# Reordering the score levels of a chunked recurrence so that products of 64 weight columns follow one another

## The chip, the cores and the metric

The kernel runs on one core of a Trainium2 chip. The metric is device time in microseconds (us), the median of a few executions: 2794.36 us for the kernel before, from three runs between 2793.24 and 2797.0 us.

## What is computed

One layer of a streaming encoder over 2048 positions of width 1024: a normalised input is projected and split among three mixers, a gated short convolution, an HGRN2 recurrence with a decay per channel, and a gated DeltaNet recurrence. Their outputs are gated, summed and projected back. The change touches the scores of the HGRN2 recurrence alone. In the reference, cut to them, with `g` the running sum of the logarithms of the decays:

```python
diff = gc[..., :, None, :] - gc[..., None, :, :]
decay = masked_exp(diff, causal)
scores = jnp.einsum('bhtk,bhtsk,bhsk->bhts', qc, decay, kc)
o = jnp.einsum('bhts,bhsv->bhtv', scores, vc) + ...
```

A score at (t, s) weighs query t with key s through a decay between the two positions that differs from channel to channel.

## The kernel before, in words

The program has a projection, the two recurrences (`recur`) and a merge. `recur` goes through 16 windows of 128 positions, w = 0 to 15, and handles both recurrences in each: 8 heads of the DeltaNet ("c") and 4 of HGRN2 (the "other" recurrence). Every engine has its instructions in an order written out by hand (the loops `for w in range(win)` of each engine's block), and semaphores tie the engines together. TensorE works off its list in that order, so a product that waits holds up all that stand behind it.

**The score levels.** The 128x128 score matrix of a head is made in seven levels, l = 0 to 6. Level l fills the blocks of b = 2^l rows next to the diagonal blocks of that size: for each pair of neighbouring blocks, keys on the left and queries on the right are scaled by exponentials of the decays' differences to the border between them, and multiplied. Of one level, GpSimd takes the differences (`differences`, L1690), ScalarE the exponentials (`level_exp`, L2074), VectorE scales keys and queries (`level_kq`, L2299, the operation on L2306), TensorE multiplies (`scores`, L1841), and VectorE puts the blocks into the score matrix A (`level_pred`, L2308). Buffers and semaphore counts go by place in the order; before the change place l does level l. Semaphores: `scores` at place l waits for `level_kq` at place l, `level_kq` at place l+2 for `scores` at place l, and `level_pred` at place l for `scores` at place l.

The levels have three forms of products. Levels 1 to 4 (L1865) have 128 columns of weights and 64 moving columns; their blocks are put into A by one predicated copy (L2320). Level 5 (L1861) has 64 weight columns; it is put into A by two plain copies (L2315, L2316). Level 6 (L1858) has 64 weight columns too, and one plain copy (L2312). Each has one product for each of the 4 heads, and each product shows in the trace as two MATMUL records, so a level has 8 records.

**What stands around them.** The other recurrence inverts a triangular matrix of each head, by 16x16 blocks first and then by doubling to 32, 64 and 128. On TensorE, doubling level l is `level_w` and then `level_z`, each of 8 heads, 16 records. Those of level 4 and `level_w` of level 5 (L1887, L1909) have 128 weight columns; `level_z` of level 5 (L1906), `level_w` of level 6 (L1885) and `level_z` of level 6 (L1903) have 64. The order on TensorE from there on is:

```
level_w(5)  scores(1)  level_z(5)  scores(2)  level_w(6)  scores(3)  level_z(6)  scores(4)
products_e  scores(5)  products_o(0)  scores(6)  products_o(1)  products_ds ... norms
```

`products_e` (L1920), `products_o` (L1936, L1937) and `products_ds` (L1949) have 128 weight columns. `norms` (L1778) of the window after next closes the window; ScalarE's key norms follow it, then ScalarE's exponential of level 0, which the first VectorE operation of the next window awaits.

VectorE's order in the same stretch: `level_pred(1)`, `level_64` (two transposes L2338 that `level_w(6)` awaits, four copies L2342), `level_kq(3)`, `level_pred(2)`, `unit_diagonal` (the memset of X on L2260, which waits for a DMA that brings X), `level_kq(4)`, three rows of `substitute` (six operations, L2272 and L2275), `level_pred(3)`, `level_128` (two copies L2347 into R, which `products_e` awaits), `level_kq(5)`, `level_pred(4)`, `substitute`, `level_kq(6)`, `level_pred(5)`, `substitute`, `level_pred(6)`, `substitute`. X belongs to the next window; the last window has no `unit_diagonal` and no `substitute`.

Below, wide means 128 weight columns and narrow means 64.

Of the kernel before, what the change touches and what calls it, by code (L numbers as in the profile page):

```python
# [18 lines left out]
I32 = mybir.dt.int32  # L19
ALU = mybir.AluOpType  # L20
ACT = mybir.ActivationFunctionType

P = 128
LEVELS = P.bit_length() - 1
# [58 lines left out]
def free_ap(ap, offset, dims):  # L83

    return bass.AP(ap.tensor, ap.offset + offset, [list(ap.ap[0])] + [list(x) for x in dims])
# [417 lines left out]
P1, P2, P3, P4, P5, P6, P7 = range(7)  # L503
BASE = 4
SUB = 1 << BASE


def whole_blocks(d, heads):
# [4 lines left out]
def diagonal_blocks(d, heads):  # L513

    return bass.AP(d.tensor, d.offset, [[SUB * P + SUB, heads * P // SUB], [P, SUB], [1, SUB]])


def project(nc, dm, io, keep, front, h_dram, s_dram, y_dram, g_dram):
# [78 lines left out]
    with ExitStack() as c:  # L597
# [20 lines left out]
        four = lambda t, g: t[:, 4 * g:4 * g + 4, :]  # L618
        inverse = free_ap(E[0][0:V * P // SUB, 0, :], 0, [[SUB, SUB], [1, SUB]])
        own_sems = []  # L620

        def sem(n):
            own_sems.append(nc.alloc_semaphore("p_" + n))
            return own_sems[-1]
# [15 lines left out]
        ak_out, x_in, x_set, x_banked, x_step, xi_made, xi_out = (sem(n) for n in ("ak_out", "x_in", "x_set", "x_banked", "x_step", "xi_made", "xi_out"))  # L640
        x_steps = 2 * (SUB - 2)
        zeroed, step, masks_set, masks_cut = sem("zeroed"), sem("step"), sem("masks_set"), sem("masks_cut")
# [63 lines left out]
        with nc.Block() as block:  # L706
# [240 lines left out]
            def _(act):  # L947
# [133 lines left out]
                def first_inverses():  # L1081
                    act.wait_ge(x_step, x_steps)
                    fn(begun["XI"][:], inverse, ACT.Copy).then_inc(xi_made, 1)
                    fn(begun["XT"][:], free_ap(inverse, 0, [[1, SUB], [SUB, SUB]]), ACT.Copy).then_inc(xi_made, 1)

# [79 lines left out]
            def _(dve):  # L1165
# [257 lines left out]
                def first_unit_diagonal():  # L1423
                    dve.wait_ge(x_in, 16)
                    nc.vector.memset(free_ap(begun["X"][:], 0, [[SUB + 1, SUB]]), 1.0).then_inc(x_set, 1)

                def first_substitution():
                    dve.wait_ge(x_banked, 1)
                    for j in range(SUB - 2, 0, -1):
                        at, n = 2 * (SUB - 2 - j), SUB - 1 - j  # L1430
# [72 lines left out]
def recur(nc, dm, io, keep, front, lead, s_dram, y_dram):  # L1503
# [16 lines left out]
    with ExitStack() as c:  # L1520
        sb = lambda n, s, d=F32: c.enter_context(nc.sbuf_tensor(n, s, d))
        masks = {**keep["masks"], **front["masks"]}
# [17 lines left out]
        dx, hx, kql = sb("dx", [P, 2, HOP]), sb("hx", [P, 2, HOP]), sb("kql", [P, 2, HOP])  # L1540
        hx_inv = sb("hx_inv", [P, HOP])
        egh, qe, ke, A = sb("egh", [P, H, P]), sb("qe", [P, HOP]), sb("ke", [P, H, P]), sb("A", [P, H, P])
# [4 lines left out]
        sems, per = {}, {}  # L1547
# [23 lines left out]
        def wait(engine, w, name, k):  # L1571

            if w * per[name] + k > 0:
                engine.wait_ge(sems[name], w * per[name] + k)
# [5 lines left out]
        growth = lambda l: flat(exp_bank[l]) if l in exp_bank else hx[:, l % 2, :]  # L1580
# [8 lines left out]
        with nc.Block() as block:  # L1589
# [76 lines left out]
            def _(pool):  # L1666
                tt = nc.gpsimd.tensor_tensor
# [20 lines left out]
                    tt(dec[:], dec[:], db[:], ALU.mult).then_inc(sems["dm_ready"], 1)  # L1688

                def differences(w, l):  # L1690
                    u, b = w % 2, 1 << l
                    if l == 0:
                        pool.wait_ge(h_in[u], 16 * (w // 2) + 16)
                    wait(pool, w, "h_exp", l - 1)
                    if l < LEVELS:
                        halves = [[2 * b, HOP // (2 * b)], [1, b]]
                        left, right = (free_ap(hin[:, u, NG, :], at, halves) for at in (0, b))
                        mid = free_ap(hin[:, u, NG, :], b - 1, [[2 * b, HOP // (2 * b)], [0, b]])
                        tt(free_ap(dx[:, l % 2, :], 0, halves), left, mid, ALU.subtract)  # L1699
                        tt(free_ap(dx[:, l % 2, :], b, halves), mid, right, ALU.subtract).then_inc(sems["dx_ready"], 1)  # L1700
                    else:
                        end = free_ap(hin[:, u, NG, :], last, [[P, H], [0, P]])
                        tt(dx[:, l % 2, :].rearrange("p (h n) -> p h n", n=P), hin[:, u, NG:NG + H, :], end, ALU.subtract).then_inc(sems["dx_ready"], 1)
# [23 lines left out]

                begun_before(pool, "la_ready", "db_ready", "dm_ready", "qg_ready", "qe_ready")
                differences(0, 0)
                differences(0, 1)  # L1730
                pool.wait_ge(split, 2)
                log_decays(1)
# [30 lines left out]
            def _(pe):  # L1763
# [77 lines left out]
                def scores(w, l):  # L1841
                    if l == 0:
                        wait(pe, w, "h_kq", 2)
                        wait(pe, w - 1, "sqh_ready", 1)
                        wait(pe, w - 1, "t1h_ready", 1)
                    else:
                        wait(pe, w, "h_kq", l + 2)
                        if l == 1:
                            wait(pe, w - 1, "y_h", 1)
                        else:  # L1850
                            wait(pe, w, "h_pred", l - 1)
                    for h in range(H):
                        cut = slice(h * P, (h + 1) * P)
                        a, b = (kql[:, 0, cut], kql[:, 1, cut]) if l == 0 else (kql[:, l % 2, cut], kql[:, l % 2, cut])
                        if l == 0:
                            x = mm(HB[0][:, h, :], a, b, start=True, stop=True)
                        elif l == LEVELS - 1:
                            x = mm(HB[l % 2][0:P // 2, h, 0:P // 2], a[:, 0:P // 2], b[:, P // 2:P], start=True, stop=True)  # L1858
                        elif l == LEVELS - 2:
                            blocks = lambda at: kql[:, l % 2, at + h * P // 2:at + (h + 1) * P // 2]  # L1860
                            x = mm(HB[l % 2][0:P // 2, h, 0:P // 2], blocks(0), blocks(HOP // 2), start=True, stop=True)  # L1861
                        else:

                            n = 1 << l
                            x = mm(HB[l % 2][:, h, 0:P // 2].rearrange("p (a b) -> p a b", b=n), a,  # L1865
                                   free_ap(kql[:, l % 2, :], h * P + n, [[2 * n, P // (2 * n)], [1, n]]), start=True, stop=True)
                    x.then_inc(sems["m_hs"], 1)
# [124 lines left out]
                turn_k(0)  # L1992
                turn_hv(0)
                scores(0, 0)
                decays_between(1)
                scores(0, 1)
                decays_from_start(1)
                products_kq(1)
                scores(0, 2)
                for w in range(win):  # L2000
                    v = w + 1
# [218 lines left out]
            def _(dve):  # L2220
                tt, ts, stt, pred = nc.vector.tensor_tensor, nc.vector.tensor_scalar, nc.vector.scalar_tensor_tensor, nc.vector.copy_predicated
# [75 lines left out]
                    tt(A[:], HB[0][:], free_ap(pairs, 0, [[0, H], [1, P]]), ALU.mult).then_inc(sems["h_pred"], 1)  # L2297

                def level_kq(w, l):  # L2299
                    b = 1 << l  # L2300
                    wait(dve, w, "h_exp", l + 1)
                    wait(dve, w, "m_hs", max(1, l - 1))
                    kq = free_ap(hin[:, w % 2, KH, :], 0, [[2 * b, HOP // (2 * b)], [HOP + b, 2], [1, b]])
                    shape = lambda t: t.rearrange("p (n a b) -> p n a b", a=2, b=b)
                    apart = lambda t: t.rearrange("p (a n b) -> p n a b", a=2, b=b)
                    tt((apart if l == LEVELS - 2 else shape)(kql[:, l % 2, :]), kq, shape(growth(l)), ALU.mult).then_inc(sems["h_kq"], 1)  # L2306

                def level_pred(w, l):  # L2308
                    wait(dve, w, "h_pred", l)
                    wait(dve, w, "m_hs", l + 1)  # L2310
                    if l == LEVELS - 1:
                        nc.vector.tensor_copy(A[0:P // 2, :, P // 2:P], HB[l % 2][0:P // 2, :, 0:P // 2]).then_inc(sems["h_pred"], 1)  # L2312
                    elif l == LEVELS - 2:
                        n = 1 << l
                        nc.vector.tensor_copy(A[0:n, :, n:2 * n], HB[l % 2][0:n, :, 0:n])  # L2315
                        nc.vector.tensor_copy(A[2 * n:3 * n, :, 3 * n:P], HB[l % 2][n:2 * n, :, n:2 * n]).then_inc(sems["h_pred"], 1)  # L2316
                    else:
                        n = 1 << l
                        blocks = lambda at, step, heads: free_ap(at, 0, [[heads, H], [step, P // (2 * n)], [1, n]])
                        pred(blocks(A[:, 0, n:P], 2 * n, P), blocks(masks["upper"][:, l, n:P], 2 * n, 0).bitcast(I32),  # L2320
                             blocks(HB[l % 2][:, 0, :], n, P)).then_inc(sems["h_pred"], 1)

                def level_32(w):
# [79 lines left out]
                nc.vector.memset(SH[:], 0.0).then_inc(zeroed, 1)  # L2403
                keys(1)
                level_kq(0, 1)
                dve.wait_ge(pairs_set, 1)
                pair_scores(0)
# [474 lines left out]
```

## Time and profile before

| | |
|---|---|
| median of three runs | 2794.36 us (2793.24 to 2797.0) |
| profiled execution, span from the first to the last instruction | 2792.7 us |
| its own time | not listed apart from the span; the median lies 1.7 us above the span |
| mean granted TensorE clock over the span | 0.988 |
| the 16 windows of the recurrence | about 1640 to 2247 us of the span |

A row of a timeline gives the start and the length of a group of like instructions, both in us, the engine (PE is TensorE, DVE is VectorE, ACT is ScalarE, POOL is GpSimd), the line of the kernel, the operation, the tiles it writes and reads, the shape (for a product rows*columns of the weights, then the moving operand), the count, and in brackets the idle time before it with what ended it. Matmuls are pipelined, and their ends are modelled: the distance from one start to the next tells what a product costs. b_h is the bank of the scores, b_g that of the inversion, kql the scaled keys and queries, A the score matrix.

### The profile page before, as it was taken

What the parts mean: (1) busy time and instruction counts of PE and PEld (TensorE: products, weight loads), DVE (VectorE), ACT (ScalarE), POOL (GpSimd) and SP (SyncE); (2) the same over time, 40 slices, a digit from 0 to 9 for tenths busy, and PEclk for the clock granted to TensorE, in tenths of its full rate; (3) what the DMA queues carried; (4) which work ended last, traced back from release to release, by engine and by line L of the source; (5) the groups of instructions that cost most, each with busy time, mean ns of one, the idle gap of its engine ahead of it and who ended that gap; (6) DMA issues with size and microseconds to landing.
All of it is one profiled execution on the core that took longest, in us unless ns stands there. A gap on an engine that the chain in (4) does not pass through costs nothing. (4 is left out here: it accounts for less than half of the span.)

```text
span 2792.7 us, 39243 instructions
## 1 busy us (share of the span) xinstructions
PE 2707.8 (97%) x14071; PEld 2263.1 (81%) x14071; DVE 1839.4 (66%) x2869; ACT 1241.5 (44%) x2153; POOL 1462.6 (52%) x1127
## 2 busy tenths in 40 slices
PE   7999999999997999999999979999999998999999
PEld 5788888888886888888887868888888877888887
DVE  7777777772338778777833368878888864445353
ACT  7444444444444444343445446655556543222221
POOL 0555555555445455555555466667777545353541
PEclk9999999999999999999999989999999999999999
DMA  6333333333453433332343356655566566555562
GB/s 191 98 114 88 109 109 93 108 106 95 117 155 117 125 101 100 98 113 84 113 131 96 106 147 157 156 130 137 129 155 157 138 202 220 165 182 173 174 179 73
DMA packets 537000, 366.03 MB, mean 131 GB/s; under 512 B 65526, under 2 KB 469096, under 8 KB 536808
## 3 DMA queue, kind: packets, MB, share of 16 engines
q1 hardware_dynamic: 536808, 363.52, 45.8%
q8 instruction: 114, 1.87, 0.3%
q14 instruction: 78, 0.64, 0.1%
HBM read 251.27 MB, written 112.20 MB: 130 GB/s over the span
## 5 line engine op out<-in xcount | busy, mean ns | idle before, releaser
L849 POOL TENSOR_TENSOR w_low<-w_raw,w_high 128x512 fp32r<-128x512 f32 x479 | 687.0, 1440 | 635.1 <-ACT w_high L957 635.1
L887 PE MATMUL p_x<-h_high,w_high 128*128 128x512 f32 x1280 | 501.4, 392 | 14.3 <-ACT u L1139 9.9
L887 PE MATMUL p_x<-h_low,w_high 128*128 128x512 f32 x1280 | 499.5, 390 | 0.0
L887 PE MATMUL p_x<-h_high,w_low 128*128 128x512 f32 x1280 | 499.3, 390 | 0.0
L957 ACT ACTIVATE w_high<-w_raw 128x512 fp32r<-128x512 f32 x479 | 296.4, 626 | 250.5 <-PE p_z L887 141.3
L887 PEld LDWEIGHTS p_x<-h_high,w_high 128*128 128x128 f32 x1280 | 241.1, 188 | 68.3 <-ACT u L1139 12.0
L887 PEld LDWEIGHTS p_x<-h_high,w_low 128*128 128x128 f32 x1280 | 241.0, 188 | 50.3 <-issue 0.5
L887 PEld LDWEIGHTS p_x<-h_low,w_high 128*128 128x128 f32 x1280 | 241.0, 188 | 50.4
L887 PE MATMUL p_z<-h_high,w_high 128*128 128x512 f32 x640 | 249.1, 389 | 0.0
L887 PE MATMUL p_z<-h_high,w_low 128*128 128x512 f32 x640 | 249.0, 389 | 0.0
L887 PE MATMUL p_z<-h_low,w_high 128*128 128x512 f32 x640 | 249.0, 389 | 0.0
L1248 DVE TENSOR_TENSOR c_raw<-p_z,u 128x512 f32<-128x512 f32 x72 | 49.8, 691 | 233.5 <-PE p_x L887 179.7
L2612 POOL TENSOR_TENSOR m_wo_low<-m_wo_raw_lead,m_wo_high 128x512 fp32r<-128x512 f32 x86 | 117.5, 1367 | 164.1 <-ACT m_wo_high L2716 164.0
L849 POOL TENSOR_TENSOR w_low<-w_s,w_high 128x512 fp32r<-128x512 f32 x80 | 114.8, 1435 | 100.7 <-ACT w_high L957 100.1
L1699 POOL TENSOR_TENSOR dx<-hin 128x256 f32<-128x256 f32 x112 | 76.7, 685 | 138.4 <-ACT hx L2091 120.0
L2759 DVE TENSOR_TENSOR w_raw<-b_o,ring 128x512 f32<-128x512 f32 x96 | 65.7, 690 | 121.3 <-PE b_o L2661 96.4
L1264 DVE SCALAR_TENSOR_TENSOR ring<-c_raw,cols,ring 128x512 f32<-128x512 f32 x128 | 142.3, 1111 | 4.5
L2661 PE MATMUL b_o<-m_yh,m_wo_high 128*128 128x512 f32 x512 | 138.1, 392 | 6.6 <-ACT m_yh L2707 5.5
L887 PEld LDWEIGHTS p_z<-h_high,w_high 128*128 128x128 f32 x640 | 120.1, 188 | 25.5 <-DVE c_raw L1248 0.4
L887 PEld LDWEIGHTS p_z<-h_low,w_high 128*128 128x128 f32 x640 | 120.1, 188 | 24.9
L887 PEld LDWEIGHTS p_z<-h_high,w_low 128*128 128x128 f32 x640 | 120.1, 188 | 24.9
L2661 PE MATMUL b_o<-m_yh,m_wo_low 128*128 128x512 f32 x512 | 137.8, 391 | 0.9 <-POOL m_wo_low L2612 0.9
(340 smaller groups left out, 5954.4 us busy)
## 6 DMA issues: line engine op xcount, KB each, us to landing
w_raw<-in_w_in_dram SPq DMA_DIRECT2D x160, 512.0 KB, 5.2
branch_scratch<-ring SPq DMA_DIRECT2D x176, 256.0 KB, 5.2
gate_scratch<-ring SPq DMA_DIRECT2D x96, 256.0 KB, 6.0
ring<-gate_scratch SPq DMA_DIRECT2D x96, 256.0 KB, 3.9
hin<-branch_scratch SPq DMA_DIRECT2D x16, 1280.0 KB, 11.7
zin<-branch_scratch SPq DMA_DIRECT2D x16, 1024.0 KB, 7.4
m_wo_raw_lead<-in_w_out_c_dram SPq DMA_DIRECT2D x43, 256.0 KB, 3.0
xin<-in_x_dram SPq DMA_DIRECT2D x16, 512.0 KB, 4.0
```

The source lines that it names most:

```text
L849: nc.gpsimd.tensor_tensor(wl(j), place(p, j), wh(j).bitcast(F32), ALU.subtract).then_inc(low, 1)
L887: x = nc.tensor.matmul(to[:], w(j)[:, k, :], h[:, j, k, :], start=(opens and k == 0 and a == 0), stop=(k == HK - 1 and a == 2), skip_group ...
L957: fn(wh(j), place(p, j), ACT.Copy).then_inc(high, 1)
L1248: tt(of_unit(p, 1, 1), Z[p % 2][:], u3[:], ALU.add).then_inc(c22, 1)
L1264: link(stt(out, src, w, out, ALU.mult, ALU.add))
L1699: tt(free_ap(dx[:, l % 2, :], 0, halves), left, mid, ALU.subtract)
L2612: tt(wl[:, u % SLOTS, :, :], wraw(u), raw(wh[:, u % SLOTS, :, :]), ALU.subtract).then_inc(w_low, 1)
L2661: x = nc.tensor.matmul(bank, w[:, u % SLOTS, k, :], y(4 * i + k), start=(i < 3 and k == 0 and a == 0), stop=(i != 2 and k == 3 and a == 2))
L2759: tt(to, bank, gt[:, b, :], ALU.mult).then_inc(gated, 1)
```

## The change

A table says which level is done at which place: place 2 does level 5, place 3 level 6, and places 4, 5, 6 do levels 2, 3, 4. Buffers, banks and semaphores still go by place. Differences, scalings, products and copies take their block size from the level. Counts of instructions, and the place of each in its engine's order, stay.

```diff
+LEVEL_AT = (0, 1, 5, 6, 2, 3, 4, 7)
...
                 def differences(w, l):
-                    u, b = w % 2, 1 << l
+                    u, b = w % 2, 1 << LEVEL_AT[l]
...
+                    level = LEVEL_AT[l]
                     for h in range(H):
...
-                        elif l == LEVELS - 1:
+                        elif level == LEVELS - 1:
                             x = mm(HB[l % 2][0:P // 2, h, 0:P // 2], a[:, 0:P // 2], b[:, P // 2:P], start=True, stop=True)
-                        elif l == LEVELS - 2:
+                        elif level == LEVELS - 2:
...
-                            n = 1 << l
+                            n = 1 << level
...
                 def level_kq(w, l):
-                    b = 1 << l
+                    b = 1 << LEVEL_AT[l]
...
-                    tt((apart if l == LEVELS - 2 else shape)(kql[:, l % 2, :]), kq, shape(growth(l)), ALU.mult).then_inc(sems["h_kq"], 1)
+                    tt((apart if LEVEL_AT[l] == LEVELS - 2 else shape)(kql[:, l % 2, :]), kq, shape(growth(l)), ALU.mult).then_inc(sems["h_kq"], 1)
...
                 def level_pred(w, l):
                     wait(dve, w, "h_pred", l)
                     wait(dve, w, "m_hs", l + 1)
-                    if l == LEVELS - 1:
+                    level = LEVEL_AT[l]
+                    if level == LEVELS - 1:
...
-                    elif l == LEVELS - 2:
-                        n = 1 << l
+                    elif level == LEVELS - 2:
+                        n = 1 << level
...
-                        n = 1 << l
+                        n = 1 << level
...
-                        pred(blocks(A[:, 0, n:P], 2 * n, P), blocks(masks["upper"][:, l, n:P], 2 * n, 0).bitcast(I32),
+                        pred(blocks(A[:, 0, n:P], 2 * n, P), blocks(masks["upper"][:, level, n:P], 2 * n, 0).bitcast(I32),
```

With it the order on TensorE reads, by weight columns: level_z(5) 64, scores at place 2 (level 5) 64, level_w(6) 64, scores at place 3 (level 6) 64, level_z(6) 64, and then 128 in scores at places 4, 5 and 6 and all that stands between them.

## Rows read from the trace of the kernel before

**Rows 1.** The page: span, and the engines' busy time over it.

```profile
span 2792.7 us, 39243 instructions
PE 2707.8 (97%) x14071; PEld 2263.1 (81%) x14071; DVE 1839.4 (66%) x2869; ACT 1241.5 (44%) x2153; POOL 1462.6 (52%) x1127
```

**Rows 2.** Timeline of TensorE in window 9.

```profile
2005.56 1.15 PE L1906 MATMUL b_g<-R,W 128*64 128x64 f32 x16
2006.63 1.10 PE L1865 MATMUL b_h<-kql 128*128 128x64 f32 x8
2007.67 1.15 PE L1885 MATMUL b_g<-T,ak_odd 128*64 128x64 f32 x16
2008.95 1.10 PE L1865 MATMUL b_h<-kql 128*128 128x64 f32 x8
2009.98 1.14 PE L1903 MATMUL b_g<-R,W 64*64 64x64 f32 x16
2011.06 1.10 PE L1865 MATMUL b_h<-kql 128*128 128x64 f32 x8
2012.00 2.00 PE L1920 MATMUL b_g<-r,R 128*128 128x128 f32 x16
2013.93 0.68 PE L1861 MATMUL b_h<-kql 128*64 128x64 f32 x8
...
2019.02 1.06 PE L1949 MATMUL b_m<-e,ks 128*128 128x128 f32 x8
```

**Rows 3.** Timeline of VectorE in the same window.

```profile
2006.51 0.54 DVE L2338 STREAM_TRANSPOSE T<-b_g 32x128 f32<-32x128 f32 x2
2007.08 1.22 DVE L2342 COPY R<-b_g 32x128 f32<-32x128 f32 x4
2008.23 0.67 DVE L2306 TENSOR_TENSOR kql<-hin,b_m 128x512 f32<-128x512 f32 x1
2008.83 0.41 DVE L2320 COPY_PREDICATED A<-w_raw,b_h 128x256 f32<-128x256 int32 x1
...
2009.29 0.69 DVE L2306 TENSOR_TENSOR kql<-hin,b_m 128x512 f32<-128x512 f32 x1
...
2011.06 0.42 DVE L2320 COPY_PREDICATED A<-w_raw,b_h 128x256 f32<-128x256 int32 x1
2011.39 0.74 DVE L2347 COPY R<-b_g 64x256 f32<-64x256 f32 x2
...
2014.88 0.27 DVE L2315 COPY A<-b_h 32x128 f32<-32x128 f32 x1
2015.16 0.28 DVE L2316 COPY A<-b_h 32x128 f32<-32x128 f32 x1
```

**Rows 4.** Waits in the recurrence: us in total, times, longest us.

```profile
DVE X L2260 <- DMA X<-an_scratch: 9.0, 9, 2.0
```

**Rows 5.** Timeline of VectorE in the last window.

```profile
2230.30 0.43 DVE L2320 COPY_PREDICATED A<-w_raw,b_h 128x256 f32<-128x256 int32 x1 [0.34 <-PE b_h L1865]
```

**Rows 6.** Timeline of TensorE: three windows in which X came late.

```profile
1856.58 1.46 PE L1865 MATMUL b_h<-kql 128*128 128x64 f32 x8 [0.91 <-DVE kql L2306]
1858.40 3.78 PE L1920 MATMUL b_g<-r,R 128*128 128x128 f32 x16 [0.36 <-DVE R L2347]
...
1973.65 3.46 PE L1920 MATMUL b_g<-r,R 128*128 128x128 f32 x16 [0.72 <-DVE R L2347]
...
2050.35 2.05 PE L1920 MATMUL b_g<-r,R 128*128 128x128 f32 x16 [0.71 <-DVE R L2347]
```

**Rows 7.** Busy us (count) by stretch; columns PE, PEld, DVE, ACT, POOL, clock, DMA.

```profile
1857.17:1863.99 6.82, 6.46 (x33) 5.93 (x33) 4.69 (x18) 1.98 (x4) 6.82 (x5) 0.50 0.00 0
2087.50:2124.44 36.94, 36.80 (x294) 32.58 (x295) 31.61 (x91) 22.37 (x44) 26.50 (x25) 1.00 0.59 148
...
1858.40:1898.37 39.97, 39.53 (x294) 35.01 (x295) 31.62 (x90) 22.16 (x43) 26.00 (x24) 0.93 0.56 138
...
1973.65:2012.00 38.35, 38.21 (x295) 33.99 (x295) 31.77 (x90) 21.82 (x43) 25.57 (x24) 0.96 0.57 143
```

## The prediction

> **What bounds the kernel now.** I read the page first. TensorE is busy 97% of the span [rows 1], which invites the thought that every microsecond taken from it is a microsecond won. But a busy TensorE is drawn with modelled ends, so I went on to the stretch that the change touches, once per window of the recurrence, and laid the timelines of TensorE and VectorE over each other [rows 2, 3].
>
> On TensorE the reader should see alternation: 16 narrow products, 8 wide, 16 narrow, 8 wide, 16 narrow, 8 wide, then products_e. One wide product costs (2.00 - 1.10)/8 = 0.1125 us and one narrow product (1.15 - 0.68)/8 = 0.059 us, from groups of 16 and 8 of each kind [rows 2]. Scores at place 2 take 2007.67 - 2006.63 = 1.04 us from start to start where 8 x 0.1125 = 0.90 would do; level_z(5) takes 1.07 where 16 x 0.059 = 0.94 would do. So a change of width costs about 0.14 us in each direction, 0.28 us for a pair, and that is what the change removes.
>
> On VectorE the reader should see a list without holes [rows 3]: the two transposes after level_z(5) start at 2006.51, and from there to the end of the two copies into R at 2012.13 one operation follows the other, 5.6 us. products_e starts at 2012.00, just behind the first of these copies (2011.39 + 0.74/2 + handover, about 2011.8). The scores at place 3 start at 2008.95, just when the scaling that began at 2008.23 and took 0.67 has ended, at 2008.90. So between level_z(5) and products_e both engines arrive together, and VectorE's list ends there whatever TensorE saves. In 9 windows it ends even later, since the memset of X waits for a DMA, 9.0 us in all and 2.0 at the longest [rows 4].
>
> **The change, part by part.** Windows undisturbed by anything last 36.94 us from one products_e to the next [rows 7]; I add up what a window gains and loses, against the profiled span of 2792.7 us, and lay the sum on the median, 1.7 us above it.
>
> *TensorE from level_z(5) to products_e.* Now 2012.00 - 2005.56 = 6.44 us. After: 64 narrow products (16 + 8 + 16 + 8 + 16) x 0.059 = 3.78, one pair of changes 0.28, 8 wide products 0.90, together 4.96: TensorE alone would be 1.48 us earlier. Whether level_w(6), which writes the other half of the partitions, or level_z(6), which has 64 rows, costs a change of its own inside the group isn't in the trace: between 0 and 0.14 each time. I take 0; TensorE waits there anyway, as the next step shows.
>
> *VectorE in the same stretch.* The level 6 copy that now stands at place 3 is one plain copy, and I price it like the predicated copy of 0.42 there. Place 2 gets level 5 with two copies: 2015.16 + 0.28 - 2014.88 = 0.56 us, in place of 0.41 [rows 3], 0.15 to 0.18 more with the step between them. The scalings keep their size: the two at places 3 and 4, with blocks of 8 and 16, take 0.67 and 0.69, alike. What leans on the transposes stays where it is, because level_z(5) still follows wide products. So level_w(6) ends near 2008.0, the scores at place 3 still start at 2008.95 after a wait of about 1.0 us, level_z(6) and the scores at place 4 follow until about 2011.5, and products_e waits another 0.5 us for the copies into R, now done at 2011.8 + 0.18. It starts at about 2012.03, where it starts now. In the 9 windows with a late X the 0.18 us disappear in that wait, and products_e starts when it does today. **The 1.48 us saved turn into waits.**
>
> *TensorE from products_e to products_ds.* Now 2019.02 - 2012.00 = 7.02 us. After: 64 products, all wide (16 + 8 + 16 + 8 + 16), x 0.1125 = 7.20. The two narrow score levels had brought back more through their cheaper products than their changes of width cost. Loss 0.18 us in a window. This stretch is on the path: what follows runs through norms, ScalarE's key norms and the start of VectorE's next list. 15 windows x 0.18 = 2.7 us. VectorE's copies at places 5 and 6 get 0.15 us shorter together, off the path.
>
> *GpSimd, ScalarE and the DMA queues.* Differences and exponentials keep their elements and places; only block sizes change. If a difference took longer, the exponentials of places 5 and 6 would be late, and the scalings there stand behind the copies into R. The queue of SyncE issues the same DMAs in the same order. I cost all this at nothing.
>
> *First and last window.* The last has neither memset nor substitution, so VectorE waits for TensorE, 0.34 us before place 3's copy [rows 5]. There TensorE's gain counts, between 0 and 1.3 us. I take 0.5, near that wait.
>
> *The clock.* Twice among these windows the granted clock fell to 0.50, the lower of its two levels (1.2 in place of 2.4 GHz): for 6.82 us from 1857.17 [rows 7], and around 1973.65. Each time TensorE had been held up twice just before: idle 0.91 and then 0.36 us in the first, 0.72 before products_e in the second, and products_e then took 3.78 and 3.46 us in place of 2.00 [rows 6]. A third window with much the same waiting, 0.71 us before products_e at 2050.35, kept its clock: 2.05 us [rows 6]. So of the three windows with the most waiting two fell. After the change TensorE waits some 1.5 us in every window, and on top of it what X is late. I take the share of two in three over to the 9 windows with a late X, which gives 6 falls, 4 more than now, and none to the others, where the waits are parted by some 2.5 us of dense products. The price of a fall: the periods that follow the two are 39.97 and 38.35 us against 36.94 [rows 7], 3.0 and 1.4 more; I take 2.0, below their mean, as the longer one also holds a late X. 4 x 2.0 = 8.0 us. The ends: no further fall, 0; falls in 12 more windows at 2.0, 24 us.
>
> **Sum:** 2.7 - 0.5 + 8.0 = 10.2 us more. 2794.4 + 10.2 = **2804.6 us**.
>
> **The rivals.**
>
> *No more falls of the clock.* Then 2.7 - 0.5 = 2.2 us more, 2796.6 us. For it: the work between two products_e is the same, the narrow products pack it more tightly, and one of three windows with long waits kept its clock. Against it: the two that fell had single holes below 1 us, and the new ones are as long and come in every window. The Trainium skill, "TensorE: Matmul & The Clock Gate", section "Why this matters for your kernels", warns of long idle gaps between bursts of matmuls; by that rule short holes such as these cost no clock, and this rival's time would come out. The trace doesn't agree: the clock fell after holes of 0.91 and 0.72 us [rows 6]. Another section of that page, "A second HAM failure mode: psum-queue depth-cycling", says that frequent short idling between groups of matmuls makes the clock swing, which is what I forecast.
>
> *Falls in nearly every window.* 24 + 2.2: 2820.6 us. For it: the waits come in every window. Against it: where X is in time the two waits are parted by those 2.5 us of products, and the window of 2050.35 kept its clock with waits that were hardly parted at all.
>
> *TensorE is the bound after all (faster).* One mechanism: products_e comes earlier by what TensorE saves. 1.48 - 0.18 = 1.30 us a window, 15 windows, 19.5 us: 2774.9 us. For it: 97% busy. It decides only if VectorE's 5.6 us between transposes and R shrink below about 4.1, and nothing in the change shortens that list.
>
> *The change doesn't do what it says.* If the inner steps of the narrow group cost changes of width after all, up to 0.28 us twice, TensorE only waits that much less: 2796.6 us or the forecast, by the clock.
>
> **How the numbers follow.** Forecast, some more falls: 0.47. No more falls: 0.30. Falls nearly everywhere: 0.10. Faster: 0.08. Inner changes remain: 0.05. A measurement of this kernel can tell about 0.2%, 5.6 us, from no change. One or two further falls stay within that, so I move a little from the forecast to it: slower 0.54, same 0.37, faster 0.09. The range leaves out the faster rival and falls nearly everywhere: from 2793.5 (the rival of no further fall, with 1.3 us more from the last and first windows and the spread of the runs) to 2816 (six further falls at the dear price of 3.0, 2796.6 + 18.0, and the spread of the runs).
>
> **What would show it.** Right: waits of about 1 us before the scores at place 3 and about 0.5 before products_e in every window; scores at places 2 and 3 at 0.47 us each; products_e to products_ds at 7.2 us; undisturbed windows at 37.1 us; a clock of 0.50 in more stretches than two. Wrong: windows near 35.6 us, which would mean that VectorE's list had slack; or waits as said with the clock at 1.00, which leaves the first rival.

## The result: slower by 0.6%, and the profile after

The changed kernel takes 2811.78 us (median of 4 runs, 2807.0 to 2815.28), the kernel before 2793.8 us in the runs beside it (4 runs, 2787.97 to 2797.0): a ratio of 1.0062, interval 1.0043 to 1.0081. The forecast was 2804.6 us, slower, by more falls of TensorE's clock. The profiled execution took 2812.94 us, with a span of 2811.2. The mean granted clock was 0.983 or 0.984 in each of the four runs of the changed kernel, and 0.986 to 0.992 in the 40 runs of the kernel before that stand beside the experiments.

The page of the changed kernel, span and engines, answers to [rows 1]:

```profile
span 2811.2 us, 39243 instructions
PE 2707.9 (96%) x14071; PEld 2270.1 (81%) x14071; DVE 1839.6 (65%) x2869; ACT 1240.6 (44%) x2153; POOL 1460.7 (52%) x1127
```

The span grew by 18.5 us, but no engine's busy time by more than 0.2, weight loads (PEld) apart, which grew by 7.0. On TensorE this hides two things that cancel in the sum: products that no longer pay for changes of width (an undisturbed period now shows 35.93 us of busy time, before 36.80), and products at half the clock.

The timeline of TensorE in window 9 of the changed kernel stands beside [rows 2]; the bracket is the idle time ahead of an instruction and what ended it:

```profile
2017.20 1.15 PE L1908 MATMUL b_g<-R,W 128*64 128x64 f32 x16
2018.18 0.51 PE L1863 MATMUL b_h<-kql 128*64 128x64 f32 x6
2018.51 0.27 PE L1887 MATMUL b_g<-T,ak_odd 128*64 128x64 f32 x1
2018.53 0.28 PE L1863 MATMUL b_h<-kql 128*64 128x64 f32 x2
2018.61 1.04 PE L1887 MATMUL b_g<-T,ak_odd 128*64 128x64 f32 x15
2020.59 0.68 PE L1860 MATMUL b_h<-kql 128*64 128x64 f32 x8 [0.94 <-DVE kql L2308]
2021.20 1.14 PE L1905 MATMUL b_g<-R,W 64*64 64x64 f32 x16
2022.27 1.10 PE L1867 MATMUL b_h<-kql 128*128 128x64 f32 x8
2023.78 2.05 PE L1922 MATMUL b_g<-r,R 128*128 128x128 f32 x16 [0.41 <-DVE R L2350]
2025.67 1.00 PE L1867 MATMUL b_h<-kql 128*128 128x64 f32 x8
...
2031.03 1.06 PE L1951 MATMUL b_m<-e,ks 128*128 128x128 f32 x8
```

The narrow group does what it promises: level_z(5), the scores at place 2 and level_w(6) follow each other without a gap, 2018.18 to 2018.61 for eight products of the scores where [rows 2] needs 1.04 us. Then TensorE stands still for 0.94 us before the scores at place 3 and for 0.41 before products_e. From level_z(5) to products_e it is 2023.78 - 2017.20 = 6.58 us, against 6.44; from products_e to products_ds 7.25, against 7.02.

The timeline of VectorE in the same window, beside [rows 3]:

```profile
2018.14 0.54 DVE L2341 STREAM_TRANSPOSE T<-b_g 32x128 f32<-32x128 f32 x2
2018.72 1.22 DVE L2345 COPY R<-b_g 32x128 f32<-32x128 f32 x4
2019.87 0.66 DVE L2308 TENSOR_TENSOR kql<-hin,b_m 128x512 f32<-128x512 f32 x1
2020.46 0.27 DVE L2318 COPY A<-b_h 32x128 f32<-32x128 f32 x1
2020.75 0.29 DVE L2319 COPY A<-b_h 32x128 f32<-32x128 f32 x1
2021.12 0.07 DVE L2262 MEMSET X<- 64x16 f32 x1
2021.22 0.69 DVE L2308 TENSOR_TENSOR kql<-hin,b_m 128x512 f32<-128x512 f32 x1
...
2022.99 0.41 DVE L2315 COPY A<-b_h 64x256 f32<-64x256 f32 x1
2023.32 0.74 DVE L2350 COPY R<-b_g 64x256 f32<-64x256 f32 x2
```

The list starts as early after level_z(5) as before (0.94 us, before 0.95) and still has no wait, but from its transposes to the copies into R it takes 2023.32 - 2018.14 = 5.18 us, before 2011.39 - 2006.51 = 4.88. All of the 0.30 lies between the start of the copy at place 2 (now the first of level 5's two) and the next scaling: 2021.22 - 2020.46 = 0.76, before 2009.29 - 2008.83 = 0.46.

Behind the first window the clock fell in seven windows instead of two. The first row below is an undisturbed period from one products_e to the next; the next seven are 2 us of each of the seven windows, with TensorE at products_e or just ahead of it, and the last is the whole fall of the second of them. These are busy times by stretch of the changed kernel, with the columns of [rows 7]:

```profile
1986.51:2023.78 37.27, 35.93 (x294) 32.07 (x294) 31.57 (x90) 22.17 (x43) 26.12 (x25) 1.00 0.59 148
...
1709.40:1711.40 2.00, 1.98 (x9) 1.99 (x10) 1.90 (x7) 0.13 (x1) 2.00 (x2) 0.50 0.00 0
1784.40:1786.40 2.00, 1.97 (x9) 1.93 (x9) 1.83 (x9) 1.03 (x3) 2.00 (x4) 0.50 0.00 0
1825.40:1827.40 2.00, 1.80 (x8) 1.78 (x8) 1.83 (x10) 1.37 (x3) 1.74 (x3) 0.50 0.00 0
1866.40:1868.40 2.00, 1.26 (x6) 1.26 (x7) 1.83 (x8) 1.42 (x3) 1.24 (x3) 0.50 0.00 0
1907.30:1909.30 2.00, 2.00 (x9) 1.96 (x10) 1.85 (x9) 1.08 (x3) 2.00 (x3) 0.50 0.03 8
2060.90:2062.90 2.00, 2.00 (x9) 1.97 (x10) 1.86 (x9) 1.25 (x3) 1.83 (x2) 0.50 0.03 8
2101.90:2103.90 2.00, 1.82 (x9) 1.63 (x9) 1.93 (x7) 1.23 (x2) 2.00 (x3) 0.50 0.03 8
...
1784.30:1791.10 6.80, 6.67 (x31) 6.63 (x31) 4.71 (x19) 2.77 (x5) 6.80 (x7) 0.50 0.01 2
```

The window of the fourth of them in TensorE's timeline (0.50 is the lower of the clock's two levels, 1.2 GHz):

```profile
1867.14 1.97 PE L1867 MATMUL b_h<-kql 128*128 128x64 f32 x8 [1.68 <-DVE kql L2308]
1868.96 3.78 PE L1922 MATMUL b_g<-r,R 128*128 128x128 f32 x16
1872.54 1.27 PE L1867 MATMUL b_h<-kql 128*128 128x64 f32 x8
...
1878.16 1.06 PE L1951 MATMUL b_m<-e,ks 128*128 128x128 f32 x8
```

Here X was late by 2.14 us, the longest of nine such waits (us in total, times, longest; in the kernel before they are in [rows 4]):

```profile
DVE X L2262 <- DMA X<-an_scratch: 11.2, 9, 2.1
```

So the scores at place 4 waited 1.68 us on top of the wait at place 3. They and products_e then ran at half speed, 3.78 us for the latter instead of 2.00, and products_e to products_ds took 9.20 instead of 7.25 us.

The place where the 18.5 us were lost can be read from the first and last start of products_e (one line's instructions; the vt row is the first window, the r row the 15 others), first in the kernel before, then after:

```profile
L1920 PE MATMUL b_g<-r,R x240: 275/275/582, 1708.0 to 2233.9; 128*128 128x128 f32 x120
L1920 PE MATMUL b_g<-vt,R x16: 274/421/527, 1669.8 to 1673.0; 128*128 128x128 f32 x16
```

```profile
L1922 PE MATMUL b_g<-r,R x240: 274/275/583, 1709.4 to 2252.9; 128*128 128x128 f32 x120
L1922 PE MATMUL b_g<-vt,R x16: 275/275/377, 1671.9 to 1673.7; 128*128 128x128 f32 x16
```

From the first start to the last it is 564.1 us before and 581.0 after, +16.9 for 15 periods. The start itself came 2.1 us later, in stages that the change doesn't touch (it lies between 1669.0 and 1673.5 in the profiles of this study), and what follows the last start is 0.5 us shorter. The 16.9 us divide so: 14 undisturbed periods of 37.25 instead of 36.94 us and the shorter last one, 33.17 instead of 33.24, give 4.3; the rest, 12.6, is falls and late X. Each of the seven falls lengthened products_e to products_ds by 1.5 to 2.6 us, 15.3 in all, where the two of before had cost 2.6 and 1.5. The vt rows show that the kernel before had a third fall, in its first window (median 421 ns for a product, now 275), which isn't there after the change; products_e to products_ds took 6.68 us there and now takes 5.46. In the kernel before, by stretch:

```profile
1669.40:1672.80 3.40, 3.40 (x18) 3.40 (x18) 2.88 (x10) 0.81 (x2) 3.40 (x3) 0.50 0.00 0
```

### The profile page after: what moved, and what is told of

It reads as the page before. It is cut to its first block and busy times, and to the rows that moved or that the text cites. A ratio compares the mean times of both kernels' runs of the same rounds, so it can differ in the third digit from the quotient of the medians.

```text
span 2811.2 us, 39243 instructions
## 1 busy us (share of the span) xinstructions
PE 2707.9 (96%) x14071; PEld 2270.1 (81%) x14071; DVE 1839.6 (65%) x2869; ACT 1240.6 (44%) x2153; POOL 1460.7 (52%) x1127
```

## The experiments

Two questions were open: whether the waits cause the falls, or only accompany them, and whether the saved 1.48 us could be had if VectorE's list were shorter. The theory: VectorE's list between the transposes and R ends the stretch, TensorE's savings turn into waits, and the waits drop the clock. Its rivals: the falls come from the late X alone; or the order, with its narrow products, costs by itself. No run below leaves out or changes a part of the computation.

**Filling the waits** (the changed kernel, with narrow products that nothing reads while TensorE would wait for VectorE, 8 before the scores at place 3, 4 before those at place 4):

```diff
+                def filler(w, l, n):
+                    wait(pe, w, "h_pred", l - 1)
+                    for i in range(n):
+                        mm(HB[l % 2][0:P // 2, i % 4, P // 2:P], keep["ones"][:, 0:P // 2], ident[:, 0:P // 2], start=True, stop=True)
...
                     level_w(w, 6)
+                    filler(w, 3, 8)
                     scores(w, 3)
                     level_z(w, 6)
+                    filler(w, 4, 4)
                     scores(w, 4)
```

> The changed kernel, with products added that nobody reads: 8 narrow ones (16 records, about 0.94 us) in TensorE's wait before the scores at place 3, and 4 (8 records, 0.47 us) before those at place 4. They shorten no wait of VectorE. Theory (the waits let the clock fall): undisturbed periods stay at 37.25 us, falls go from seven windows to at most three, and the time comes down by 2 to 2.5 us for each fall that goes: 2796 to 2803 us. Rival, narrow products count for little and lower the clock themselves: falls stay, 2810 to 2815 us. Rival, the loss is the 0.2 us a window of wide scores alone: no change in time, 2812 us.

Measured: 2795.05 us, ratio 1.0010 (0.9999 to 1.0021), 1 us below the expected range, and no fall between the first window and the last. A row of TensorE's timeline and one period of it by stretch:

```profile
2122.57 0.68 PE L1860 MATMUL b_h<-kql 128*64 128x64 f32 x8 [0.18 <-DVE kql L2315]
```

```profile
2126.62:2163.93 37.31, 37.12 (x318) 33.34 (x319) 31.53 (x90) 22.13 (x43) 25.90 (x24) 1.00 0.58 148
```

The period is that of the changed kernel, 37.31 beside 37.27: the products take up waiting time and nothing else. X was still late in 8 windows (9 in the changed kernel), the order was the new one, and the clock stayed at 1.00 (2.4 GHz), though a wait of up to 0.7 us was left before products_e. So neither the late X nor the order with its narrow products drops the clock by itself: the falls went when the idle time was filled. All ten runs had a mean granted clock of 0.989 to 0.991, the changed kernel 0.983 to 0.984. The medians give a price too: 1.0062 - 1.0010 = 0.0052, times 2793 = 14.5 us, 2.1 for each of seven falls. The two intervals leave it open by some 6 us, and X, waited for 7.9 us here instead of 11.2, may have a part in it.

**Level 6 alone in the earlier place:**

```diff
-LEVEL_AT = (0, 1, 5, 6, 2, 3, 4, 7)
+LEVEL_AT = (0, 1, 2, 6, 3, 4, 5, 7)
```

> Half of the change: places 2 to 6 do levels 2, 6, 3, 4, 5, so that only scores at place 3 are narrow between level_w(6) and level_z(6), and place 6 stays narrow (level 5). VectorE's list up to R is as before the change. Theory: products_e comes when it did, scores at place 4 or products_e wait some 0.6 us, products_e to products_ds take about 7.15 us, undisturbed periods 37.05 us; falls of the clock in two to five windows; 2795 to 2803 us. Rival, TensorE is the bound: one pair of changes less in this stretch, 0.28 + 0.4 us a window, 2784 us.

Measured: 2797.54 us, 1.0021 (1.0010 to 1.0032). Undisturbed periods are those of the kernel before: products_e comes 6.24 us after level_z(5), 0.20 earlier, and products_e to products_ds takes 7.16, 0.14 more. So VectorE's list had left TensorE 0.2 us, no more: products_e stands 0.46 us behind the first copy into R, as in the changed kernel. The profiled execution, faster than the median at 2794.51, had one fall behind its first window, fewer than expected:

```profile
1784.59:1821.53 36.94, 36.74 (x294) 32.49 (x294) 31.50 (x90) 21.93 (x42) 25.87 (x25) 1.00 0.59 149
1974.03:2012.75 38.72, 38.36 (x295) 34.12 (x295) 31.64 (x90) 21.81 (x43) 25.68 (x24) 0.96 0.57 142
```

The timeline of TensorE in two windows with a late X, first ahead of the period with the fall, then in a window that kept its clock:

```profile
1972.21 1.10 PE L1867 MATMUL b_h<-kql 128*128 128x64 f32 x8 [0.53 <-DVE kql L2308]
1974.03 3.49 PE L1922 MATMUL b_g<-r,R 128*128 128x128 f32 x16 [0.71 <-DVE R L2350]
```

```profile
1858.85 1.10 PE L1867 MATMUL b_h<-kql 128*128 128x64 f32 x8 [1.47 <-DVE kql L2308]
1860.67 2.05 PE L1922 MATMUL b_g<-r,R 128*128 128x128 f32 x16 [0.71 <-DVE R L2350]
```

The same wait of 0.71 us before products_e cost the clock with 0.53 us ahead of it and did not with 1.47, nor in two more windows with 1.08 and 0.67. So the length of the waits doesn't decide by itself whether the clock falls. With level 6 alone the loss is a third (0.21 of 0.62%); the wait of 0.94 us at place 3 isn't there. How many falls the ten timed runs had isn't known, as one was profiled; that one had the highest mean granted clock of the ten, 0.992, the nine others 0.986 to 0.989.

**VectorE's list shortened, first try.** The memset of X and the first substitution step, which stand between the copies of places 2 and 4, go behind the copies into R. ScalarE's copy of X's blocks is moved back too. In the new order and, with the table of the order before, in the old:

```diff
-                    if more:
-                        unit_diagonal(v)
                     level_kq(w, 4)
-                    if more:
-                        substitute(v, (14, 13, 12))
                     level_pred(w, 3)
                     level_128(w)
+                    if more:
+                        unit_diagonal(v)
                     level_kq(w, 5)
+                    if more:
+                        substitute(v, (14, 13, 12))
                     level_pred(w, 4)
...
-                    if v < win:
-                        blocks_in(v)
                     level_exp(w, 5)
                     level_exp(w, 6)
                     if v < win:
                         level_exp(w, 7)
+                        blocks_in(v)
```

> The changed kernel, with the memset of X, the first three rows of the substitution (VectorE) and ScalarE's copy of X behind the copies into R; nothing is left out. Theory (VectorE's list from the transposes to R ends the stretch, and the late X with it): products_e comes about 0.6 us earlier after level_z(5) in windows where X is in time and up to 2 us earlier where it is late, since only the wait of about 0.9 us before the scores at place 3 stays; periods of products_e near 36.7 us in all windows, at most two falls of the clock to 0.50; 2776 to 2788 us. Rival, the narrow group itself is slow: as the changed kernel, about 2812 us. Rival, the narrow products lower the clock whatever the waits are: falls stay in six or more windows, 2795 to 2805 us.

> The order of levels as before the change, with the same move of X and of the first substitution rows. Theory: the late X (9 us in the kernel before) no longer holds products_e, and its two falls of the clock go; products_e follows the scores at place 4 without a wait, periods near 36.9 us in all windows; 2779 to 2787 us, some 4 us more than the same move with the new order, as TensorE is then what ends the stretch and the alternation costs it 1.2 us less the 0.9 that stay as a wait. Rival, the late X costs nothing because something else is late at the same time: about 2794 us.

Measured: 2807.26 us (1.0059, 1.0041 to 1.0078) in the new order and 2807.62 (1.0065, 1.0046 to 1.0084) in the old. Both expectations were missed, and the reason is in the timeline of VectorE in the new order, and of TensorE right behind it:

```profile
1978.63 0.17 DVE L2273 TENSOR_TENSOR part<-X,b_m 64x14 f32<-64x14 f32 x1 [1.78 <-ACT b_m L2132]
```

```profile
1982.47 1.10 PE L1867 MATMUL b_h<-kql 128*128 128x64 f32 x8 [1.15 <-DVE kql L2307]
```

products_e did come earlier, 6.01 us after level_z(5), which is what a shorter list should give. But ScalarE's copy, now behind the last exponential, made VectorE wait 1.78 us in the substitution, and the scaling for place 6 stands behind it in the list. The scores there were late, and products_e to products_ds took 8.90 us in this window and 8.55 to 8.6 in most. Three short falls were left. In the old order the loss shows at products_ds, which waits for ScalarE's XT (waits of the old order: us in total, times, longest):

```profile
PE b_m L1951 <- ACT XT L2140: 15.2, 15, 1.2
```

The gain of one stretch was lost in the next: the move of ScalarE's copy was the mistake, not that of VectorE's step.

**Second try: the same, with ScalarE's copy only one exponential later.**

```diff
-                    if v < win:
-                        blocks_in(v)
                     level_exp(w, 5)
+                    if v < win:
+                        blocks_in(v)
                     level_exp(w, 6)
```

> As the changed kernel with X and the first substitution rows behind R, but ScalarE copies X right after the exponential of place 5, before those of places 6 and 7, so that VectorE's rows need not wait for it. Theory: products_e 6.0 us after level_z(5) in all windows, products_e to products_ds 7.25 us again, periods near 36.7 us, three or four short falls of the clock (1.4 us each); 2779 to 2787 us. Rival, VectorE's whole list with ScalarE's XT at its end bounds the window, so what is won before products_e is waited for before products_ds: periods 37.2 us, 2787 to 2793 us.

> The same move in the order of levels of before. Theory: products_e 6.44 us after level_z(5), products_e to products_ds 7.02 us, periods 36.9 us in all windows whether X is late or not, no falls of the clock between the first window and the last; 2779 to 2785 us, the same as with the new order within 4 us. Rival, as above: 2787 us or more.

Measured: 2790.81 us (0.9987, 0.9972 to 1.0002) in the new order, 2789.19 (0.9984, 0.9973 to 0.9994) in the old. In the new order products_e stands 6.01 us behind level_z(5), products_e to products_ds is 7.20, and X is no longer waited for. Both times lie in the range of the rival, and its reason shows in the starts: from products_ds, whose second group waits for ScalarE's XT, to norm_c, the products behind it, it takes 2.48 us, in the kernel before 2.22, so that the undisturbed period is 36.91 us and not the 36.7 expected. Two periods of it by stretch, one undisturbed and one with a fall, and the wait ahead of the fall in its timeline:

```profile
1707.15:1744.06 36.91, 35.97 (x297) 32.08 (x296) 31.59 (x90) 22.33 (x44) 26.70 (x25) 1.00 0.59 149
1781.06:1819.22 38.16, 37.23 (x295) 33.53 (x296) 31.54 (x90) 22.37 (x43) 26.56 (x25) 0.96 0.57 144
```

```profile
1778.33 0.68 PE L1860 MATMUL b_h<-kql 128*64 128x64 f32 x8 [0.94 <-DVE kql L2308]
```

Six such falls are left, at 1780.8, 1855.9, 1931.0, 2043.7, 2118.7 and 2193.8 us, each after nothing but this one wait of 0.94 us. The mean granted clock was 0.987 or 0.988 in all ten runs. The old order with the same list has no fall behind its first window, and its period is longer, since products_ds waits there for XT (a period by stretch, and the waits between 1700 and 2200 us):

```profile
1968.19:2005.54 37.35, 37.03 (x297) 32.56 (x296) 31.60 (x90) 22.40 (x45) 26.71 (x25) 1.00 0.58 147
```

```profile
PE b_m L1951 <- ACT XT L2140: 2.4, 13, 0.2
```

**Both together: the new order, the shorter list, and 8 unread products before the scores at place 3.** The edit is the one above and `filler(w, 3, 8)` alone.

> The new order with X behind R and with 8 narrow products that nobody reads in the wait before the scores at place 3. Theory: no fall of the clock between the first window and the last, otherwise as without the added products, so 1.4 us less for each fall that was there: 2776 to 2783 us. Rival, falls have another cause than the wait: no difference.

Measured: 2781.08 us, ratio 0.9956 (0.9940 to 0.9972), faster than both kernels. Its period by stretch, and the wait at place 3:

```profile
1743.67:1780.58 36.91, 36.73 (x312) 32.79 (x312) 31.49 (x90) 22.46 (x44) 26.69 (x25) 1.00 0.59 149
```

```profile
1777.96 0.68 PE L1860 MATMUL b_h<-kql 128*64 128x64 f32 x8 [0.18 <-DVE kql L2314]
```

The undisturbed period is the same 36.91 us as without the unread products, and no fall is left between the first window and the last; the mean granted clock was 0.990 or 0.991 in all six runs. The difference of the medians, 2790.81 - 2781.08 = 9.7 us, is 1.6 for each of six falls; in the profiled executions 8.4 of it lie between the first products_e and the last, 1.4 each. Against the old order with the same list (2789.19) the new one, filled, now gains 8.1 us.

## Why the prediction was right, and where it was off

*TensorE's savings turn into waits*: right. The changes of width disappear where it said, the wait before the scores at place 3 is 0.94 us (about 1.0 forecast) in every window but the first, and that before products_e 0.41 (0.5) in the undisturbed ones. That VectorE's list sets the end is more than argued: once its step was moved (second try), products_e stood 0.57 us closer to level_z(5).

*products_e at about 2012.03, that is 0.03 us later*: the term was too small; it moved by 0.14 (6.58 against 6.44). The list grew by 0.30 us, not by the 0.15 to 0.18 of two copies in place of one: the step from the second copy over the memset to the scaling took 0.13 more. About half of the growth was hidden, because in the kernel before products_e had followed the scores at place 4 and not the copy (no wait stands at its row in [rows 2]).

*products_e to products_ds at 7.20, +0.18*: it measured 7.25, +0.23. The two small terms make 0.37 us, of which 0.31 arrives in the undisturbed period, forecast at 37.1 and now at 37.25: 4.7 us in 15 periods, where 2.7 stood.

*The last window, -0.5*: the stretch is 6.01 instead of 6.44 us there, -0.4.

*In the 9 windows with a late X the 0.18 us disappear*: X itself came later than before, 11.2 us of waits in all instead of 9.0, so these windows lost time beside the falls.

*Clock falls, four more at 2.0*: the mechanism is right and shown by the filled run. The term was mis-sized in both factors: five more behind the first window, and 15.3 / 7 = 2.2 us each, since six of the seven last some 6.8 us, as the longer one of before did. That all seven would be windows with a late X was right too; seven of nine fell, not two in three, and they are those in which X was late by 0.88 us or more (0.57 and 0.67 in the other two). Falls and late X together cost 12.6 us more instead of 8.0: the falls 10.0 of it, with the one of the first window, which the forecast doesn't count and which went.

Added up, the spans differ by 4.7 for 15 periods (2.7 forecast), -0.4 for the last window (-0.5), 12.6 for falls and late X (8.0), and, not forecast, 2.1 by which the first window began later in the profiled execution and -0.5 behind the last: +18.5 us beside the forecast of +10.2. The 2.1 are not shown to come from the change.

Of the rivals, *no more falls* is refuted by the seven rows, and the rule on long gaps (the Trainium skill, "TensorE: Matmul & The Clock Gate", section "Why this matters for your kernels") doesn't cover this case: no hole ahead of a fall here exceeded 1.7 us, and the second try fell six times after single holes of 0.94. What another section of that page, "A second HAM failure mode: psum-queue depth-cycling", tells of another kernel, a clock that swings with frequent short idling, is what these rows show. *TensorE is the bound* failed at the point named: the list didn't become shorter. *The change doesn't do what it says* is refuted by the narrow group's rows. *Falls nearly everywhere*: seven of the 15 windows; where X was in time the waits of 0.94 and 0.41 us left the clock alone in this execution, yet the second try shows that 0.94 alone can be enough, so the reason given against this rival (waits parted by dense products) doesn't hold in general. Filling the idle time removed the falls in both filled runs, but why one such window falls and the next doesn't remains open.

## What to carry to other kernels

A busy share of 97% doesn't say who ends a stretch; lay the two engines' lists beside each other, for a saving on the engine that isn't last becomes idle time. Idle time on TensorE isn't neutral: waits of about 1 us, one or several in a row, could cost the clock here, and with it 1.4 to 2.6 us each time, so a reordering that packs a TensorE that isn't last should come with something for it to do, even products that nothing reads, or with a shorter list on the engine it waits for. When a step is moved off one list, follow its partners on the other engines: ScalarE's copy, two exponentials too late, took back all that VectorE had gained.

## What the runs showed of the hardware that was not expected

The falls of the second try are regular: 75.1, 75.1, 112.7, 75.0 and 75.1 us apart, that is in every second or third window, though every window has the same wait. These, 3.4 us long, lengthened products_e to products_ds by 1.4 to 1.6 us each; the long ones, 6.8 us, of windows in which X is late as well by 2.0 to 2.6.

Going from one half of the output partitions to the other inside the narrow group costs nothing: level_w(6)'s first product starts at 2018.51 us, among the last of the scores at place 2. Only 64 weight rows behind 128, at level_z(6), show a step: the eight scores ahead of it take 2021.20 - 2020.59 = 0.61 us from start to start, where 8 x 0.059 = 0.47 would do, which the prediction had taken for places 2 and 3 alike. The Trainium skill, "TensorEngine Tiling (Array Packing)", section "Key Properties", says that a change of tiling mode drains the engine and one of the tile does not; the rows fit that, with about 0.14 us at a change of form.

Eight unread products of 64 columns (16 records in the trace), which cut the wait before the scores at place 3 from 0.94 to 0.18 us, held the clock at 1.00 where it otherwise fell in six of 15 windows.

In the first window TensorE waits 1.17 us before the scores at place 3 in all seven kernels without unread products. In the four of them whose scores at place 2 are wide (the kernel before, level 6 alone, the old order twice) the clock then fell to 0.50, at 1669.3 to 1670.6 us; in the three with narrow ones it did not. With the same wait the order made a difference there, in one profile of each; how isn't shown.
